# Expert gathers of 64 rows with the spare rows fetched apart, and expert 0 picked in two column tiles

**Profiler page.** One profiled execution on the slowest core, in us unless ns is written; L12 is line 12 of the kernel. 1 busy time (PEld: TensorE's weight loads), 2 busy tenths in 40 slices (PEclk: granted clock), 3 DMA queues, 4 the chain that ended last, 5 costly groups with the idle time before them and its releaser, 6 DMA issues.

```text
span 609.6 us, 9336 instructions
## 1 busy us (share of the span) xinstructions
PE 521.1 (85%) x3626; PEld 392.8 (64%) x3627; DVE 251.9 (41%) x532; ACT 151.1 (25%) x285; POOL 65.0 (11%) x86
## 2 busy tenths in 40 slices
PE   4788999999989899999989897778889998787650
PEld 1688987898878899887775463444455555453310
DVE  2933887568934555433363111111021121111277
ACT  3434358786633613100010000000000010000010
POOL 4291400000000000100003400000010000000300
PEclk9998999999999989999969897998899999999985
DMA  8399542242217758893391699999999999999632
GB/s 226 112 215 328 169 150 67 88 130 79 81 58 238 215 167 278 299 408 159 141 396 52 214 367 381 394 407 405 408 398 393 387 391 420 414 423 426 249 93 86
DMA packets 56015, 157.11 MB, mean 258 GB/s; under 512 B 3687, under 2 KB 36163, under 8 KB 52133
## 3 DMA queue, kind: packets, MB, share of 16 engines
q1 hardware_dynamic: 47376, 135.11, 59.4%
q0 software_dynamic: 4784, 13.52, 8.1%
q10 hardware_dynamic: 3812, 7.88, 3.5%
HBM read 144.71 MB, written 11.78 MB: 257 GB/s over the span
## 4 chain that ended last, share of the span: by engine, by line
PE 69%; DMA 12%; DVE 9%; issue 5%; ACT 3%; SPq 1%; POOL 0%; DVEq 0%; POOLq 0%; ACTq 0%
PE bank L1077 25%; PE bank L864 8%; PE bank L865 8%; PE bank L866 8%; PE bank L1020 7%; DMA expert_slots<-in_w_up 5%; DMA expert_slots<-in_w_in 3%; PE bank L1070 2%; DMA expert_slots<-expert_rows,slot_i 1%; PE bank L826 1%; DMA expert_slots<-in_w_branch_rnn 1%; PE bank L949 1%; DVE work L1491 1%; DVE small L1476 1%; ACT weights_high L556 1%
## 5 line engine op out<-in xcount | busy, mean ns | idle before, releaser
L1077 PE MATMUL bank<-expert_slots,work 128*64 128x256 f32 (+3 forms) x1584 | 189.4, 413 | 15.5 <-DMA expert_slots<-in_w_gate 4.9
L1077 PEld LDWEIGHTS bank<-expert_slots,work 128*64 128x64 f32 (+1 forms) x1584 | 104.6, 138 | 88.9 <-issue 43.3
L864 PE MATMUL bank<-z_high,weights_high 128*128 128x320 f32 (+1 forms) x320 | 101.5, 317 | 9.1 <-DVE weights_low L562 5.9
L866 PE MATMUL bank<-z_high,weights_low 128*128 128x320 f32 (+1 forms) x320 | 100.5, 314 | 0.0
L865 PE MATMUL bank<-z_low,weights_high 128*128 128x320 f32 (+1 forms) x256 | 80.2, 313 | 0.0
L562 DVE TENSOR_TENSOR weights_low<-expert_slots,weights_high 128x1024 fp32r<-128x1024 f32 (+1 forms) x54 | 61.7, 1166 | 41.2 <-ACT weights_high L556 40.7
L864 PEld LDWEIGHTS bank<-z_high,weights_high 128*128 128x128 f32 x320 | 61.3, 192 | 12.8 <-DVE weights_low L562 7.2
L556 ACT CAST weights_high<-expert_slots 128x1024 fp32r<-128x1024 f32 (+1 forms) x54 | 52.4, 988 | 50.8 <-DMA expert_slots<-in_w_in 24.2
L1861 DVE SCALAR_TENSOR_TENSOR work<-work,bank 128x256 f32<-128x256 f32 (+1 forms) x18 | 7.3, 406 | 131.7 <-ACT work L1396 125.8
L866 PEld LDWEIGHTS bank<-z_high,weights_low 128*128 128x128 f32 x320 | 61.4, 192 | 0.0
L865 PEld LDWEIGHTS bank<-z_low,weights_high 128*128 128x128 f32 x256 | 48.6, 190 | 0.0
(11 more groups left out here) (277 smaller groups left out, 606.2 us busy)
## 6 DMA issues: line engine op xcount, KB each, us to landing
expert_slots<-in_w_gate SPq DMA_DIRECT2D x15, 2048.0 KB, 15.8
expert_slots<-in_w_up SPq DMA_DIRECT2D x15, 2048.0 KB, 19.6
expert_slots<-in_w_down SPq DMA_DIRECT2D x14, 2048.0 KB, 19.4
expert_slots<-in_w_in SPq DMA_DIRECT2D x19, 1024.0 KB, 5.4
expert_slots<-in_w_branch_rnn SPq DMA_DIRECT2D x4, 1024.0 KB, 7.3
expert_slots<-in_w_out SPq DMA_DIRECT2D x4, 1024.0 KB, 7.7
expert_rows<-work ACTq DMA_DIRECT2D x30, 128.0 KB, 8.1
expert_rows<-work POOLq DMA_DIRECT2D x6, 384.0 KB, 9.3
```

Source lines behind the costliest of these rows:

```text
L864: nc.tensor.matmul(o, wh[:, k, :], xh, start=(k == 0), stop=False)
L866: mm = nc.tensor.matmul(o, wl[:, k, :], xh, start=False, stop=(k == kk - 1))
L1077: mm = nc.tensor.matmul(bank[m * j:m * j + m, cols], lhsT(k), rhs(k, j), start=(k == 0), stop=(k == kk - 1))
```

**Timings so far.**

| What | Value |
|---|---|
| median of 3 runs | 609.6 us (606.17 to 609.63) |
| profiled execution: time, span | 611.43 us, 609.6 us |
| busy over the span: PE, DVE, ACT, POOL | 85%, 41%, 25%, 11% |
| mean granted TensorE clock | 0.947 |
| DMA | 157.11 MB, mean 258 GB/s |
| chain that ended last, by engine | PE 69%, DMA 12%, DVE 9%, issue 5% |
| chain, from 519.29 us | 31.66 us DMA expert_slots<-in_w_up, then PE to 566.84 us |
| expert stage | about 329 to 567 us of the span |

**Task.**

```python
def hier_moe(x, ...):                      # 320 tokens x 1024
    g_idx = argmax(x @ w_group + b_group)  # 4 groups
    e_sel = (x @ w_router + b_router)[rows, g_idx]
    top_v, top_i = top_k(e_sel, 2)         # 2 of the group's 4 experts
    top_w = softmax(top_v) * g_w
    ...
    for e in range(16):
        h = silu(x @ w_gate[e]) * (x @ w_up[e])      # 1024 -> 512
        y = y + combine[:, e:e+1] * (h @ w_down[e])  # 512 -> 1024
# z = layer_norm(ALPHA*z + mix); z = layer_norm(ALPHA*z + hier_moe(z))
```

**Modification.** A gather brings 64 rows, and `turn` makes 64-column blocks for one PSUM bank, with one copy. Rows 64 to 95 of an expert are gathered by a second indirect DMA, issued by GpSimd under a condition on the expert's count, and turned and copied inside `rest`; for expert 0 they are always gathered. GpSimd issues the spare gathers of experts 0 to 2 after it has scaled the residual rows, and those of later experts after a wait for the hidden rows of three experts earlier. The picking of expert 0 writes the two halves of the features into two column tiles (partitions 0 to 63 and 64 to 127) of one bank, with the features of the operand read at a stride, one copy to SBUF, four transposes of 128x128 in place of eight of 96x128, and one copy to columns.

```diff
@@ -365,7 +366,8 @@
         xg = [ea.take(D) for _ in range(3)]
-        xT = [ea.take(KD, CAP) for _ in range(3)]
+        xT = [ea.take(KD, FIRST) for _ in range(3)]
+        xR = ea.take(KD, REST)
         yo = [ea.take(512) for _ in range(3)]
@@ -763,8 +769,25 @@
                 nc.gpsimd.indirect_dma_start(
-                    out=xg[s][0:CAP, :], out_offset=None, in_=z1_dram[:, :],
-                    in_offset=bass.IndirectOffsetOnAxis(ap=index_i[0:CAP, i:i + 1], axis=0)).then_inc(xg_in[s], 16)
+                    out=xg[s][0:FIRST, :], out_offset=None, in_=z1_dram[:, :],
+                    in_offset=bass.IndirectOffsetOnAxis(ap=index_i[0:FIRST, i:i + 1], axis=0)).then_inc(xg_in[s], 16)
+
+            def gather_spare(i, s, done):
+
+                nc.gpsimd.indirect_dma_start(
+                    out=xg[s][FIRST:CAP, :], out_offset=None, in_=z1_dram[:, :],
+                    in_offset=bass.IndirectOffsetOnAxis(ap=index_s[0:REST, i:i + 1], axis=0)).then_inc(done, 16)
+
+            def maybe_spare(i):
+
+                has, b = rest_words(pool, i)
+                with pool.If(has > 0):
+                    if i == LAST:
+                        gather_spare(i, 0, xl_in)
+                    else:
+                        pool.wait_ge(xr_in, 16 + 16 * b)
+                        nc.gpsimd.tensor_tensor(idles[:, i:i + 1], eps, eps, ALU.add)
+                        gather_spare(i, i % 3, xr_in)
@@ -774,16 +797,27 @@
                 if i == 2:
-                    pool.wait_ge(picked, 2)
+                    pool.wait_ge(spare_ready, 1)
+                    gather_spare(0, 0, xr_in)
+                    pool.wait_ge(picked, 1)
                     scale_residual()
-            pool.wait_ge(ctrl_done, 1)
+                    pool.wait_ge(ctrl_done, 1)
+                    for spare in range(3):
+                        maybe_spare(spare)
+                if i >= 3:
+                    pool.wait_ge(hta_full, i - 2)
+                    maybe_spare(i)
             count = pool.value_load(ctrl_i[0:1, W_COUNT:W_COUNT + 1], min_val=0, max_val=NOV)
+            total = word(pool, W_TOTAL, NE)
             for v in range(NOV):
...
                     gather(NE + v, 1)
-
-            total = word(pool, W_TOTAL, NE)
+                    pool.wait_ge(hta_full, LAST + v)
+                    pool.wait_ge(xr_in, 16 + 16 * word(pool, W_BEFORE + LAST, NE) + 16 * v)
+                    nc.gpsimd.tensor_tensor(idles[:, NE + v:NE + v + 1], eps, eps, ALU.add)
+                    gather_spare(NE + v, 1, xr_in)
+
             pool.wait_ge(y_out[0], 32 * (NE // 3))
@@ -1039,11 +1073,13 @@
             pe.wait_ge(pick_made, 1)
-            for h in range(2):
-                for j in range(3):
-                    n = OUT_ROWS[j]
-                    mm = nc.tensor.matmul(TB[h][0:CAP, :], pick_0[0:n, j, :], rows[0:n, j, 512 * h:512 * h + 512], start=(j == 0), stop=(j == 2))
-                mm.then_inc(picked, 1)
+            for j in range(3):
+                n = OUT_ROWS[j]
+                feat = rows[0:n, j, :].rearrange("n (p k) -> n k p", k=KD)
+                for h in range(2):
+                    mm = nc.tensor.matmul(TB[0][FIRST * h:FIRST * h + FIRST, :].rearrange("c (k p) -> c k p", p=P), pick_0[0:n, j, :],
+                                          feat[:, 4 * h:4 * h + 4, :], start=(j == 0), stop=(j == 2))
+            mm.then_inc(picked, 1)
             keep_awake(3)
@@ -1060,14 +1096,17 @@
                 if isinstance(i, int) and i == 0:
-                    pe.wait_ge(picked_made, 2)
-                else:
-                    pe.wait_ge(xg_in[s], 16 * (n if s == 0 else n + 1))
-                wait_past(pe, xt_made, i)
-                cols = xg[s][0:CAP, :].rearrange("c (p k) -> c k p", k=KD)
-                for h in range(2):
+                    pe.wait_ge(picked_made, 1)
                     for k in range(4):
-                        mm = nc.tensor.transpose(TB[h][:, k * CAP:k * CAP + CAP], cols[:, 4 * h + k, :], ident[0:CAP, 0:CAP])
+                        mm = nc.tensor.transpose(TB[1][:, k * P:k * P + P], picked_rows[:, k * P:k * P + P], ident)
+                    mm.then_inc(xt_full, 1)
+                    return
+                pe.wait_ge(xg_in[s], 16 * (n if s == 0 else n + 1))
+                pe.wait_ge(xt_made, i)
+                cols = xg[s][0:FIRST, :].rearrange("c (p k) -> c k p", k=KD)
+                for k in range(KD):
+                    dst, eye = TB[0][:, k * FIRST:k * FIRST + FIRST], ident[0:FIRST, 0:FIRST]
+                    mm = nc.tensor.transpose(dst, cols[:, k, :], eye) if k else nc.tensor.matmul(dst, cols[:, k, :], eye, start=True, stop=True)
                 mm.then_inc(xt_full, 1)
@@ -1084,13 +1123,13 @@
                     pe.wait_ge(g_in[s], 16 * (n + 1 if s else n))
-                tiles(HB[s], slice(0, 256), lambda k: xT[s][:, k, 0:FIRST],
+                tiles(HB[s], slice(0, 256), lambda k: xT[s][:, k, :],
                       lambda k, j: w_gate[s][:, k, 256 * j:256 * j + 256], KD, FIRST)
...
                     pe.wait_ge(u_in[s], 16 * (n + 1 if s else n))
-                tiles(HB[s], slice(256, 512), lambda k: xT[s][:, k, 0:FIRST],
+                tiles(HB[s], slice(256, 512), lambda k: xT[s][:, k, :],
                       lambda k, j: w_up[s][:, k, 256 * j:256 * j + 256], KD, FIRST).then_inc(full, 1)
@@ -1140,8 +1179,18 @@
                 pe.wait_ge(yb_made, b + 1)
-                tiles(BB, slice(0, P), lambda k: xT[s][:, k, FIRST:CAP], lambda k, j: w_gate[s][:, k, P * j:P * j + P], KD, REST)
-                tiles(BB, slice(P, 2 * P), lambda k: xT[s][:, k, FIRST:CAP], lambda k, j: w_up[s][:, k, P * j:P * j + P], KD, REST)\
+                if last:
+                    pe.wait_ge(xl_in, 16)
+                else:
+                    pe.wait_ge(xr_in, 32 + 16 * b)
+                cols = xg[s][FIRST:CAP, :].rearrange("c (p k) -> c k p", k=KD)
+                for k in range(KD):
+                    dst, eye = BB[:, 256 + REST * k:256 + REST * k + REST], ident[FIRST:CAP, FIRST:CAP]
+                    mm = nc.tensor.transpose(dst, cols[:, k, :], eye) if k else nc.tensor.matmul(dst, cols[:, k, :], eye, start=True, stop=True)
+                mm.then_inc(xr_full, 1)
+                pe.wait_ge(xr_made, b + 1)
+                tiles(BB, slice(0, P), lambda k: xR[:, k, :], lambda k, j: w_gate[s][:, k, P * j:P * j + P], KD, REST)
+                tiles(BB, slice(P, 2 * P), lambda k: xR[:, k, :], lambda k, j: w_up[s][:, k, P * j:P * j + P], KD, REST)\
                     .then_inc(hb_full, 1)
@@ -1387,9 +1436,8 @@
             run(exo, exi, ACT.Exp).then_inc(lg_exp, 1)
-            for h in range(2):
-                act.wait_ge(picked, h + 1)
-                nc.scalar.copy(xg[0][0:CAP, 512 * h:512 * h + 512], TB[h][0:CAP, :]).then_inc(picked_made, 1)
+            act.wait_ge(picked, 1)
+            nc.scalar.copy(picked_rows, TB[0][:, :]).then_inc(picked_made, 1)
@@ -1788,7 +1836,7 @@
             alone(stt(code_0, rank[:, :, 0], 1.0, e_sum[:, :, 0], ALU.add, ALU.mult))
-            stt(pick_0, bc(cst("iota_cap").unsqueeze(1), 3, CAP), 1.0, bc(code_0.unsqueeze(2), 3, CAP), ALU.add, ALU.is_equal)\
+            stt(pick_0, bc(cst("iota_cap")[:, 0:FIRST].unsqueeze(1), 3, FIRST), 1.0, bc(code_0.unsqueeze(2), 3, FIRST), ALU.add, ALU.is_equal)\
                 .then_inc(pick_made, 1)
@@ -1830,16 +1878,20 @@
                 dve.wait_ge(xt_full, i + 1)
-                for h in range(2):
-                    cp = V.tensor_copy(xT[s][:, 4 * h:4 * h + 4, :], TB[h][:, 0:4 * CAP].rearrange("p (k c) -> p k c", c=CAP))
+                if isinstance(i, int) and i == 0:
+                    cp = V.tensor_copy(xT[s].rearrange("p (h k) c -> p k h c", h=2), TB[1][:, :].rearrange("p (k h c) -> p k h c", h=2, c=FIRST))
+                else:
+                    cp = V.tensor_copy(xT[s], TB[0][:, :].rearrange("p (k c) -> p k c", c=FIRST))
                 cp.then_inc(xt_made, 1)
...
             b = S.arrived(dve, "index")
-            V.tensor_copy(index_i[0:CAP, :], b[0:CAP, 0:NITEM]).then_inc(route_done, 1)
+            V.tensor_copy(index_i[0:FIRST, :], b[0:FIRST, 0:NITEM]).then_inc(route_done, 1)
+            V.tensor_copy(index_s[0:REST, :], b[FIRST:CAP, 0:NITEM]).then_inc(spare_ready, 1)
             dve.wait_ge(route_done, 1)
+            dve.wait_ge(spare_ready, 1)
@@ -1870,6 +1922,8 @@
             def rest(b):
+                dve.wait_ge(xr_full, b + 1)
+                V.tensor_copy(xR, BB[:, 256:512].rearrange("p (k c) -> p k c", c=REST)).then_inc(xr_made, 1)
                 silu(b + 1, th_b, hid_b, BB[:, 0:P], BB[:, P:2 * P], hb_tanh, hb_half, hb_made)
```

More of the change, by code:

```diff
@@ L289, in build @@
         index_i = sb("index_i", [P, NITEM], I32)
+        index_s = sb("spare_index", [P, NITEM], I32)
         slot_i = sb("slot_i", [P, 2, 3], I32)
@@ L376, in build @@
         own_y = yo[2]
+        picked_rows = yo[0]
```

(5 more changed lines are left out.)

**Forecast.** The prediction took the full DMA engines as the bound, the stage ending at the weight stream's start plus its bytes over bandwidth. Sum: 609.6 - 4.5 (bytes) - 3 (earlier start) + 1 (extra pass), about 603; it said 602.5 us, between 596 and 609.

**Outcome.** Run time went up by 0.91%.

The changed kernel took 615.47 us, the median of 13 runs (610.95 to 618.07), against 609.6 us before (606.17 to 611.37, 13 runs): ratio 1.0091, 95% interval 1.0066 to 1.0116. By that ratio it is 5.5 us slower. The profiled execution has a span of 616.1 us (609.6 before).

What follows compares the result with a forecast made beforehand.

Steps and rivals of the forecast that it cites:

- the DMA engines bound the stage: From about 340 to 560 us the DMA engines are full, busy share 1.01 at 384 GB/s and 1.02 at 407 GB/s.
- the end is the start plus the bytes over a fixed bandwidth: Weight stream: 13 gathers losing 32 rows each, 1.7 MB in all, save 4.2 to 6.2 us, taken as 4.5 us.
- the picking takes half the time in two column tiles: Expert 0's picking product, 5.82 us, saves some 2.9 us; with one copy fewer, the weight stream starts about 3 us earlier.
- the extra pass costs about 1 us: Eight small transposes and a copy, about 1.5 us by estimate, for two experts; counted together as 1 us given back.
- The strongest way to the other side (617 us): TensorE stalls on expert 1's late spare rows and new branches, slots free late, stream gaps: about 617 us; slower had chance 0.11.

**Why the prediction was wrong.**

Forecast were 602.5 us (596 to 609), a gain of 1.2%; the change cost 0.91% (615.5 against 609.6 us). The main cause, which the prediction did not consider: GpSimd now waits, reads the expert's count and branches before it issues the next gather. So each gather of the later rounds goes out 1.8 to 3.4 us behind the round's gate weights, and mostly behind its up weights too, where it went out 0.1 to 7.8 us ahead of the gate weights, and the weight stream that fills the stage runs slower. One MB of weights took 2.53 us of the 16 DMA engines between 375 and 550 us, where it took 2.47. The kernel before with nothing but its gathers made late in this way took 0.72% longer (0.34 to 1.11%), at 2.53 us per MB; with the same reads and branches placed behind the gather it was level (ratio 1.0006, 0.9973 to 1.0038), at 2.48 us per MB. The changed kernel with only its gathers put back in their old place was level too (1.0013, 0.9973 to 1.0052).

Point by point:

- **That the DMA engines bound the stage held.** Their share is 1.00 to 1.01 in the later windows of the changed kernel as well; the exception is a gap after expert 1's extra pass, told below.
- **That the end is the start plus the bytes over a fixed bandwidth failed.** The prediction priced 1.7 MB fewer at 4.2 us by 407 GB/s and 6.2 us by the software queue, and took 4.5 us. The changed kernel fetches 1.57 MB less, as expert 0's spare rows are always fetched. With 1.7 MB taken off alone the kernel took 610.0 us, a ratio of 0.9993 (0.9952 to 1.0033): 2.9 us at most, and nothing that the runs can tell from zero. In one profile of that kernel the weight stream, from the issue of expert 3's gate weights to the landing of expert 14's up weights, took 208.0 us against 211.0 us. So the term was too large, and the larger error is that the rate is not fixed: in the changed kernel the mean from 375 to 550 us fell from 402 to 395 GB/s and the stream took 215.6 us. Fewer bytes are not what lowered it: with the bytes taken off alone the mean was 404 GB/s, and with the gathers made late alone 396 GB/s, with a stream of 215.2 us. The Trainium skill, "DMA: Bandwidth & Descriptors", section "Issuing engines are not separate DMA queues", says that transfers issued by the scalar, sync and gpsimd engines interleave on the same 16 DMA engines; this case agrees, in that the place of GpSimd's gathers changed the cost of SyncE's weights from 2.47 to 2.53 us per MB.
- **That the picking takes half the time in two column tiles failed.** It took 5.83 us, as before (5.82). The price was read from the hidden pass, which reads its moving operand in order; the new picking reads every eighth float. With the features read in order the same two tiles took 3.04 us, close to the 2.9 us forecast for that form. The Trainium skill, "SBUF — State Buffer", section "Door 1: The DMA port swizzle", says that SBUF has lines of 16 bytes and that each access that crosses into a new line pays; a step of eight floats is 32 bytes, and 5.83 against 3.04 us agrees. From the start of the picking to the hidden pass the change still gained 0.6 us (9.29 to 8.65 us), by the copy and the transposes that fell away, in place of 3, and to the issue of the first streamed weights 0.3 us (20.5 to 20.2 us). With the features in order that last stretch was 17.3 us, so the 3 us were there for a picking in that form.
- **That the extra pass costs about 1 us was too little, and the way it costs was another.** The 1.5 us that the prediction set for eight small transposes and a copy had no row behind it. The spare rows of expert 1 were there in time: issued at 341.05 us, landed within 8.3 us, wanted at 353.35. But their turn and the wait for its copy took 2.2 us, and in the profiled run the granted clock fell to 0.50 meanwhile, so that the products took 6.50 us in place of 3.70. Together the slot came free 5.5 us later than before, and the DMA engines then stood empty from 362.1 to 366 us. A delay of 4.1 us alone at this place cost 0.45% (0.13 to 0.77%), 2.7 us; the same delay in the pass of expert 10 cost 0.23% (-0.08 to 0.54%). So this is a second, smaller cost. Its size varies: with the gathers back in place the same pass kept the full clock and took 3.70 us in the profiled run, and so it did in the profile of the changed kernel with the picking in order. The slot still came free about 3 us later than before in both.
- **The strongest way to the other side (617 us)** was a stall of TensorE on expert 1's spare rows and on the new branches, with slots free late and gaps in the stream. It came near the time mostly by luck: the late release of one slot and a gap are seen, but not the stall on spare rows in the changed kernel, and not as the main cause.

What stays open: why a gather behind the gate weights makes the weights dearer per byte. The runs show that its place does it, not what happens in the queues. How much of the saving of bytes is left in the time is below what these runs resolve, with the gathers in their old place too.

**What to carry to other kernels.**

Where the DMA engines are full, the rate of the big stream is a measurement of this order of issue, not a constant: before adding a wait or a condition ahead of a small transfer, look at what it now falls behind, and issue the next round's transfer first and evaluate the condition after it. Price a product from a row with the same access pattern of the moving operand, not only the same tile shape. A conditional pass that runs early, while little is queued, can be on the path, as the pass of expert 1 was; for the same pass later, a delay of the same size showed no cost that the runs can tell from none.

**What was not expected of the hardware.**

- The same gathers, issued about 1.8 us behind the gate weights (and mostly 1.3 us behind the up weights) instead of 0.1 to 7.8 us ahead of the gate weights, made one MB of weights cost 2.53 us of the DMA engines instead of 2.47, and the kernel 0.72% slower.
- Two column tiles with the moving operand at a step of eight floats took 5.83 us for twelve instructions, as long as one wide tile in order (5.82), and 3.04 us in order, all at a granted clock of 0.96 to 1.00.
- Some 2.8 us of transposes of 64-row and 32-row blocks and a wait of 0.8 us for their copy were followed by products that ran in part at the lower level of the clock (1.2 of 2.4 GHz) in the pass of expert 10: 5.37 us at a mean granted clock of 0.68 in four profiles and 6.46 us at 0.55 in a fifth, against 3.70 us in all six kernels that turn no spare rows in that pass. In the pass of expert 1 the products ran at 0.50 at first in one profile (6.50 us) and at 1.00 in two others (3.70 us).
